# Output, up and down projection of a two-layer model in one block, output rows stored directly

**Trace summary.** How to read it: one execution, slowest core, us unless ns; L and a number is a source line. 1 busy time by engine, 2 the same in 40 slices (tenths; PEclk the granted TensorE clock), 3 DMA queues, 4 the chain that set the end, 5 groups by cost and what they waited for, 6 DMA issues and landing times. The chain is left out here.

```text
span 4286.5 us, 56514 instructions
## 1 busy us (share of the span) xinstructions
PE 3762.9 (88%) x22236; PEld 3202.8 (75%) x22236; DVE 1953.8 (46%) x3830; ACT 1288.1 (30%) x2903; POOL 418.6 (10%) x296
## 2 busy tenths in 40 slices
PE   5999698697888999989979978968797989999996
PEld 4888577445667999977768867854465789998775
DVE  3233577664444333335532446776443533332454
ACT  2111255452222221123331114545322322111333
POOL 0035100002100000000001530010120100000000
PEclk9999799798989999999989989988798989999998
DMA  7344312306332222255443531231353222222654
GB/s 241 117 140 164 98 56 64 99 7 246 120 133 71 74 63 72 74 186 192 165 164 105 172 124 60 66 85 53 127 199 110 104 62 75 61 74 74 225 186 168
DMA packets 299836, 500.77 MB, mean 117 GB/s; under 512 B 67141, under 2 KB 226533, under 8 KB 294912
## 3 DMA queue, kind: packets, MB, share of 16 engines
q1 hardware_dynamic: 294299, 421.83, 30.6%
q0 software_dynamic: 4608, 67.11, 3.9%
q10 hardware_dynamic: 656, 8.13, 0.6%
HBM read 391.13 MB, written 125.40 MB: 121 GB/s over the span
## 5 line engine op out<-in xcount | busy, mean ns | idle before, releaser
L1020 PE MATMUL ps<-h_hi,fu_hi 128*128 128x344 f32 x2112 | 682.0, 323 | 18.9 <-DVE fu_lo L1065 18.9
L1022 PE MATMUL ps<-h_hi,fu_lo 128*128 128x344 f32 x2112 | 678.0, 321 | 0.0
L1021 PE MATMUL ps<-h_lo,fu_hi 128*128 128x344 f32 x2112 | 676.8, 320 | 0.0
L561 PE MATMUL ps<-zi_whi,h_hi 128*128 128x468 f32 (+1 forms) x1152 | 433.4, 376 | 53.6 <-DVE zi_wlo L642 53.6
L1020 PEld LDWEIGHTS ps<-h_hi,fu_hi 128*128 128x128 f32 x2112 | 398.4, 189 | 22.5 <-DVE fu_lo L1065 19.7
L1022 PEld LDWEIGHTS ps<-h_hi,fu_lo 128*128 128x128 f32 x2112 | 400.0, 189 | 0.0
L1021 PEld LDWEIGHTS ps<-h_lo,fu_hi 128*128 128x128 f32 x2112 | 398.5, 189 | 0.0
L565 PE MATMUL ps<-zi_wlo,h_hi 128*128 128x468 f32 (+1 forms) x1024 | 384.7, 376 | 0.0
L566 PE MATMUL ps<-zi_whi,h_lo 128*128 128x468 f32 (+1 forms) x1024 | 384.5, 376 | 0.0
L1214 PE MATMUL ps<-fd_whi,fd_fhi 128*128 128x512 f32 x704 | 279.6, 397 | 41.3 <-DVE fd_flo L1302 40.6
L561 PEld LDWEIGHTS ps<-zi_whi,h_hi 128*128 128x128 f32 x1152 | 217.9, 189 | 83.3 <-DVE h_lo L638 38.4
(11 more groups left out here) (633 smaller groups left out, 7018.7 us busy)
## 6 DMA issues: line engine op xcount, KB each, us to landing
w_ahead<-w_ffn_down SPq DMA_DIRECT2D x44, 1024.0 KB, 5.6
z<-zi_z SPq DMA_DIRECT2D x112, 234.0 KB
zi_h<-z SPq DMA_DIRECT2D x64, 384.0 KB, 4.6
f_all<-fu_f SPq DMA_DIRECT2D x44, 516.0 KB, 3.4
w_ahead<-w_ffn_gate SPq DMA_DIRECT2D x44, 512.0 KB, 4.7
w_ahead<-w_ffn_up SPq DMA_DIRECT2D x44, 512.0 KB, 5.9
fd_raw<-w_ffn_down SPq DMA_DIRECT2D x22, 1024.0 KB, 5.5
zi_raw<-w_in SPq DMA_DIRECT2D x24, 936.0 KB, 5.4
```

The costliest lines, as they stand in the source:

```text
L561: nc.tensor.matmul(out, rows_hi, w_hi[:, i % 2, k, c0], start=(k == 0), stop=False)
L1020: nc.tensor.matmul(out, w_hi[f % 2][:, j, k, :], h_hi[:, k, seg], start=(k == 0), stop=False)
L1021: nc.tensor.matmul(out, w_hi[f % 2][:, j, k, :], h_lo[:, k, seg], start=False, stop=False)
L1022: m = nc.tensor.matmul(out, w_lo[f % 2][:, j, k, :], h_hi[:, k, seg], start=False, stop=(k == KD - 1))
```

**Timings so far.**

| | us |
|---|---|
| time, median of 3 runs (lowest to highest) | 4290.7 (4288.41 to 4297.17) |
| span of the profiled execution | 4286.5 |
| TensorE matmul busy in the span | 3762.9 (88%) |
| VectorE busy | 1953.8 (46%) |
| ScalarE busy | 1288.1 (30%) |
| up projection, first of three matmul lines (L1020) | 682.0 |
| down projection, first of three matmul lines (L1214) | 279.6, idle before it 41.3 |

**Computes.**

```python
y = jnp.concatenate([y_ret, y_ml, y_gdn, y_nsa], axis=-1).astype(dt)
x = x + _rmsnorm(y @ prm['w_out'][l], prm['norm_post_mix'][l])
h2 = _rmsnorm(x, prm['norm_pre_ffn'][l])
gate, ffn_conv = _causal_dwconv(st['ffn_conv'], h2 @ prm['w_ffn_gate'][l], prm['ffn_conv_w'][l])
f = (jax.nn.gelu(gate, approximate=True) * (h2 @ prm['w_ffn_up'][l])) @ prm['w_ffn_down'][l]
x = x + _rmsnorm(f, prm['norm_post_ffn'][l])
```

**Modification.**

`project_out`, `ffn_up` and `ffn_down` become one function, `dense`, with one block and one clear at its end. Buffers are laid out by hand at fixed addresses, so that those of a later part lie over those of an earlier one. The six units of the first up tile are ordered by token segment (gate and up of a segment together) in PSUM banks of their own, and the ninth tile's transposes stand between the fourth and fifth unit. The split of the first up weights stands in the loop of the output projection; the first two splits of the down projection and its first loads stand in the last up tile. Each stored row tile goes to `x_cur` and to the output, in both layers, and the copy at the end of the program is dropped.

```diff
-                    project_out(kit, env, io, l, h_hi, h_lo, ahead)
-                    kit.next_stage()
-                    ffn_up(kit, env, io, l, h_hi, h_lo, ahead)
-                    kit.next_stage()
-                ffn_down(kit, env, io, l, NextNorm(nc, c, "fd", 3), ahead)
+                    dense(kit, env, io, l, h_hi, h_lo, ahead, over)
             kit.next_stage()
-        with nc.Block() as b:
-            @b.sync
-            def _(sp):
-                st = Loads(sp, S("st"))
-                st(io["y_prompt"][0], x_cur[0:SEQ, :])
-                st(io["y_sample"][:, 0, :], x_cur[SEQ:TOK, :])
-                st.all_in()
...
+        UNITS = [(0, j, s) for s in range(3) for j in range(2)] + [(f, j, s) for f in range(1, NF) for j in range(2) for s in range(3)]
+        FIRST_BANK = {(0, 0): 6, (1, 0): 2, (0, 1): 3, (1, 1): 0, (0, 2): 1, (1, 2): 4}
+        def bank(f, j, s):
+            return FIRST_BANK[j, s] if f == 0 else (6 * f + 3 * j + s) % NBK
...
# sync
+                    if f == NF - 1:
+                        sp.wait_ge(S("summed"), 6 * (NF - 1))
+                        for pp in range(RING):
+                            load_f(pp)
+                        load_w(RING - 1)
...
                     sp.dma_start(x_cur[rows(t, height(t)), :], xt[0:height(t), t]).then_inc(S("x_stored"), 16)
+                    out = io["y_prompt"][0, rows(t), :] if t < NT else io["y_sample"][:, 0, :]
+                    sp.dma_start(out, xt[0:height(t), t]).then_inc(S("x_stored"), 16)
...
# tensor
                     if t:
                         turn_x(t - 1)
-                turn_x(TT - 1)
...
                 for f in range(NF):
+                    pe.wait_ge(S("u_low"), f + 1)
+                    for _, j, s in UNITS[6 * f:6 * f + 6]:
+                        if f == 0:
+                            if (j, s) == (0, 1):
+                                pe.wait_ge(O("h_low"), 6)
+                            elif (j, s) == (0, 0):
+                                pe.wait_ge(O("h_low"), 3)
+                            elif (j, s) == (0, 2):
+                                turn_x(TT - 1)
+                                pe.wait_ge(O("h_low"), TT)
+                            elif (j, s) == (1, 0):
+                                pe.wait_ge(O("y_scaled"), TT - 1)
+                            elif (j, s) == (1, 1):
+                                pe.wait_ge(O("y_scaled"), TT)
+                        if before[f, j, s] is not None:
+                            up_wait(pe, *before[f, j, s])
...
# scalar, end of a turn i of the output projection
+                    if i == TT - 1:
+                        act.wait_ge(O("y_turned"), TT)
+                        up_high(0)
...
# scalar, behind the read of gate segment s of up tile f
+                        if f == NF - 1 and s < 2:
+                            high(s)
...
# vector, end of a turn i of the output projection
+                    if i == TT - 1:
+                        dve.wait_ge(O("mixed"), TT - 1)
+                        up_low(0)
...
# vector, ahead of the convolution of up tile f
+                    if f == NF - 1:
+                        low(0)
+                        low(1)
...
-        kit.clear(env["down_ahead"])
+        kit.clear(env["out_ahead"], env["up_ahead"], env["down_ahead"])
```

More of the change, by code:

```diff
@@ L103, in next_stage, with clear @@
         self.sems, self.stage_ctx = {}, ExitStack()
-    def clear(self, kept=None):
-        if kept is not None:
-            self.nc.gpsimd.sem_clear(kept)
+    def clear(self, *kept):
+        for x in kept:
+            self.nc.gpsimd.sem_clear(x)
         self.nc.gpsimd.sem_clear(range(min(self.nums), max(self.nums) + 1))
@@ new lines, in dense @@
+        ogb = o_at("po_gb", [P, D])
+        ogT = o_at("po_gT", [P, KD])
+        oss = o_at("po_ss", [P, 6, TT])
+        over_hi = Place(nc, f_at.at)
+        up_hi0 = f_at("fu_hi0", [P, 2, KD, P], F32R)
+        up_lo0 = f_at("fu_lo0", [P, 2, KD, P], F32R)
+        up_hi1 = f_at("fu_hi1", [P, 2, KD, P], F32R)
+        up_lo1 = f_at("fu_lo1", [P, 2, KD, P], F32R)
+        up_hi, up_lo = [up_hi0, up_hi1], [up_lo0, up_lo1]
+        up_raw = [ahead[:, 2 * q:2 * q + 2].rearrange("p j (k n) -> p j k n", k=KD) for q in range(2)]
@@ new lines, in dense @@
+        side = f_at("fu_side", [P, NF, 19])
+        g = f_at("fu_g", [P, 2, 2 + TOK])
+        cv = f_at("fu_c", [P, 2, TOK])
+        fo = f_at("fu_f", [P, 4, TOK])
+        over_rows = Place(nc, f_at.at)
+        rows_in = f_at("fu_rin", [19, DFF])
+        rows_out = f_at("fu_rout", [10, DFF])
+        fr = over_rows("fd_f", [P, RING, 2, MOST * P])
+        third = over_hi("fd_raw", [P, 2, D])
+        w_hi = f_at("fd_whi", [P, 2, D], F32R)
+        w_lo = f_at("fd_wlo", [P, 2, D], F32R)
+        f_hi = f_at("fd_fhi", [P, 2, MOST * P], F32R)
@@ new lines, in dense, with O, two_banks, turned @@
+        f_lo = f_at("fd_flo", [P, 2, MOST * P], F32R)
+        ss = f_at("fd_ss", [P, 3, TT])
+        N = NextNorm(nc, c, "fd", 3, over)
+        xt = N.xt
+        gb, junk, low_y = over("fd_gb", [P, D]), over("fd_j", [P, D]), over("fd_low", [NB, D])
+        def O(name):
+            return S("o_" + name)
+        def two_banks(q):
+            return ps[:, q:q + 2, :].rearrange("p a n -> p (a n)")
+        def turned(q):
+            return ps[:, q:q + 2, :].rearrange("p a (k n) -> p (a k) n", k=4)
@@ new lines, in number, with up_wait, f_stored @@
+        def number(f, j, s):
+            return 2 * s + j if f == 0 else 6 * f + 3 * j + s
+        def up_wait(eng, f, j, s):
+            eng.wait_ge(S("up_read" if j else "gate_read"), 3 * f + s + 1)
+        before = {}
+        for n, unit in enumerate(UNITS):
+            same = [u for u in UNITS[max(0, n - 12):n] if bank(*u) == bank(*unit)]
+            before[unit] = same[-1] if same else None
+        def f_stored(eng, f):
+            eng.wait_ge(S(f"f_stored{f % 4}"), 16 * (f // 4 + 1))
@@ L1164, in _, with load_y, load_x @@
             def _(sp):
+                def load_y(t):
+                    if t >= 2:
+                        sp.wait_ge(O("y_turned"), t - 1)
+                    sp.dma_start(oy[:, t % 2], y_mix[rows(t), :]).then_inc(O(f"y_in{t % 2}"), 16)
+                def load_x(t):
+                    if t >= 2:
+                        sp.wait_ge(O("x_normed"), t - 1)
+                        sp.wait_ge(O(f"x_stored{t % 2}"), 16 * (t // 2))
+                    sp.dma_start(ox[:, t % 2], x_cur[rows(t), :]).then_inc(O(f"x_in{t % 2}"), 16)
@@ new lines, in load_out_w, with load_first_up @@
+                def load_out_w(k):
+                    sp.wait_ge(O("w_low"), k - 3)
+                    sp.dma_start(ahead[:, k % 4], io["w_out"][ds(l, 1), k * P:k * P + P, :]
+                                 .rearrange("a p n -> (a p) n")).then_inc(O(f"w_in{k % 4}"), 16)
+                def load_first_up(f):
+                    sp.wait_ge(O("w_low"), 6 + 2 * f)
+                    for j, name in enumerate(("w_ffn_gate", "w_ffn_up")):
+                        sp.dma_start(ahead[:, 2 * f + j].rearrange("p (k n) -> p k n", k=KD), io[name][ds(l, 1), :, f * P:f * P + P]
+                                     .rearrange("a (k p) n -> p (a k) n", p=P)).then_inc(env["up_ahead"], 16)
@@ new lines, in _ @@
+                load_y(0)
+                load_y(1)
+                gains = Loads(sp, O("gains_in"))
+                gains(ogb[:], io["norm_post_mix"][ds(l, 1), :].rearrange("a n -> (a n)").partition_broadcast(P))
+                gains(ogT[:], io["norm_pre_ffn"][ds(l, 1), :].rearrange("a (k p) -> p (a k)", p=P), slow=True)
+                sp.wait_ge(env["first_copies"], FIRST_COPIES)
+                load_x(0)
+                for k in range(4, KD):
+                    load_out_w(k)
+                load_x(1)
@@ new lines, in _, with load_up @@
+                load_first_up(0)
+                load_first_up(1)
+                for t in range(TT):
+                    if t + 2 < TT:
+                        load_y(t + 2)
+                    sp.wait_ge(O("x2_ready"), t + 1)
+                    sp.dma_start(x_cur[rows(t), :], ox[:, t % 2]).then_inc(O(f"x_stored{t % 2}"), 16)
+                    if t + 2 < TT:
+                        load_x(t + 2)
+                def load_up(f):
+                    sp.wait_ge(S("u_low"), f - 1)
+                    for j, name in enumerate(("w_ffn_gate", "w_ffn_up")):
+                        sp.dma_start(up_raw[f % 2][:, j], io[name][ds(l, 1), :, f * P:f * P + P]
+                                     .rearrange("a (k p) n -> p (a k) n", p=P)).then_inc(S(f"u_in{f % 2}"), 16)
@@ new lines, in _ @@
+                for q in range(2):
+                    sp.wait_ge(O(f"x_stored{q}"), 16 * ((TT + 1 - q) // 2))
+                for f in range(NF):
+                    if f + 2 < NF:
+                        load_up(f + 2)
+                    else:
+                        load_down(f + 2 - NF)
```

(226 more changed lines are left out.)

471 lines of the change are left out of this document (87 added, 384 removed).

**Forecast.** TensorE was taken to bound the kernel inside up tiles and stand still between stages. Gains of 27 (output to up), 28 (up to down) and 15 us (end) sum to 70: 4290.7 - 70 = 4221 us, 8 in 10 between 4206 and 4242.

**Outcome.** Change in run time: -1.6%.

| | before | after |
|---|---|---|
| time, median of 4 runs, us | 4291.2 (4288.4 to 4297.2) | 4223.1 (4219.7 to 4227.2) |
| ratio to before, 95% interval | | 0.9841 [0.9821, 0.9861] |
| span of the profiled execution, us | 4286.5 | 4219.4 |

A forecast was written before the change was run, and what follows sets the result against it.

The forecast's parts named there:

- Output to up projection: Last output matmuls through first up tile: 45.1 us falls to 28.6 plus 3; gain 13.5 us per layer, 27 in all.
- the 15.2 us that were forecast: First up tile: TensorE runs four of the six units at 3.8 us each while the ninth norm proceeds.
- the last two units: End of the first up tile, behind the wait for the ninth norm: two units at 3.8 us each.
- The 4.4 us: First up tile, behind the ninth tile's transposes: TensorE waits some 4.4 us for the last norm's three operations.
- the 3 us: Second up tile: 3 us added because it reuses early a bank that the first tile's convolution frees late.
- 28.6: Output to up hand-over after the change: four units, transposes of about 1 us, 4.4 us wait, two units; 28.6 us.
- Up to down projection: Between up and down: 13.14 us idle and about 2 us of low clock; gain 14 us per layer, 28 in all.
- The end: Program end: stores from the tiles run under matmuls, the norm's last store ends the kernel; gain 15 us, once.
- The way to slower: Up tiles: new bank order stalls TensorE 3 us in each of 44, 126 us more, 4347 us; held unlikely, slower 0.02.

**Why the prediction was right.**

The forecast was 4221 us, between 4206 and 4242, with three gains: 27 us where the output projection hands over to the up projection, 28 us where the up projection hands over to the down projection, 15 us at the end, 70 in all. Measured were 4223.1 us, 67.6 less than the 4290.7 that it started from. All three gains came where they were placed: in the traces 26.7 us, 31.6 us and 13.8 us. That the sum came within 3 us is in part luck, because sizes inside it that were off cancelled, and because code that wasn't changed took 5.5 us more in this pair of traces.

**The main cause.** TensorE stood still between the stages, waiting for a norm, for loads and for operand splits; the change runs that work beside its matmuls, and it lets the output rows leave beside them too. From the last output matmul to the end of the first up tile it took 46.4 us before and 30.3 after, between the up and the down projection TensorE stood still for 13.4 us before and not at all after, and the end took 21.7 us before and 7.9 after. From the first transposes of the output projection to the last of the norm this makes 28.5 us in layer 0 and 30.2 in layer 1. TensorE's busy time is nearly the same, 3762.9 and 3760.3 us.

**Output to up projection, forecast 13.5 us per layer.** From the start of the last output matmul to the end of the first up tile it took 46.4 and 45.8 us before, 30.3 and 30.1 after. The other up tiles then took 3.2 and 1.8 us more, about the one stall of 2.2 us, forecast as 3, for a bank that is freed behind the first tile's convolution. Net 12.9 and 13.8 us. The steps: the first four of the tile's six units (24 matmuls each) took the 15.2 us that were forecast; the wait behind the ninth tile's transposes was 3.66 us, forecast as 4.4; the last two units took 9.37 us where 7.6 were forecast. That term was mis-sized: behind those 3.66 us of standing TensorE, the granted clock of the next 9.37 us was 0.82, between the full 2.4 GHz and the lower 1.2 GHz, and 18% of the stretch, 1.7 us, was lost by it. The forecast counted the low clock before (0.89 in the first up tile) as a loss that goes, and none after. The 4.4 us and the 3 us were not worked out from any row, and both came out some 0.8 us shorter; together they make up for most of the 1.8 us. The forecast's own terms add to 28.3 us, where 28.6 is written.

Which part of the change gives this was shown by undoing it. With the three gate units, then the three up units, all behind the ninth norm, in the merged block, the hand-over took 39.4 to 40.9 us in four layers of two executions: the order by token segments is worth about 10 us, less the stall of 2.2. With the split of the first up weights put back too, it took 43.4 and 43.9, and the first up matmul came 3.0 us later: the early split is worth about 3 us. What is left to the 46.4 and 45.8 of before, 2 to 3 us, goes with the merge itself; in the trace before, ACT stood 2.7 us at the barrier there.

**Up to down projection, forecast 14 us per layer.** TensorE stood still for 13.4 and 13.5 us before and for nothing after. With only the splits put back behind the last up tile it stood still for 3.4 us, with the loads put back too for 10.1 and 10.2. So of 13.4 us the late loads were 6.7, the splits 3.4, and the barrier with the wait for stores in front of it 3.3. The forecast read 13.1 us of waiting and 2 us for the low clock behind it, and put down 14. The second part is less sure than the first: the down projection took 296.7 and 297.0 us before, 296.0 and 292.9 after, and between 292.8 and 296.0 in the eight layers of the four executions without a gap. TensorE stands still for 20 us within it before and after, so its length goes with the granted clock, 0.97 and 0.96 before, 0.96 and 0.98 after. With the gap this makes 14.0 us in layer 0 and 17.6 in layer 1.

**The end, forecast 15 us.** From the last transpose to the end it took 21.7 us before and 7.9 after. With the direct stores alone, put into the kernel before, it took 7.5 us and the kernel took 4278.0 us, 12.8 less; the down projections stayed at 297 us, so the additional stores hide there.

**The way to slower** that was named, a stall of 3 us in each of the 44 up tiles, didn't come: there is one stall of 2.2 us in a layer, in the second up tile, and TensorE waits for no bank in the twenty tiles behind it.

**What the traces don't settle.** Code that wasn't changed took 11.5 us more ahead of the output projection in layer 0 and 6.0 us less ahead of that in layer 1. Over eight traces this part lay between 2332.6 and 2344.1 us, so this is spread between executions, and a saving of 70 us and one of 73 can't be told apart by the time. The spread goes with TensorE's clock: with the first down loads and splits put back, the four executions had spans of 4235.4 us at a mean granted clock of 0.946, 4247.3 at 0.944, 4253.1 at 0.943 and 4251.0 at 0.942, and the profiled one was the first of these. With the old order of the units the profiled execution was the shortest of four too (4230.3 us at 0.946, the others 4242.8 to 4246.4 at 0.941 and 0.942). So part of the distance between a median and its trace is the clock of the execution that was profiled; what sets it is not shown.

The page "DMA: Bandwidth & Descriptors" of the Trainium skill (section "Rules for kernel authors") advises to issue a DMA early and to wait for it late, so that its fixed cost overlaps; the traces agree, with 10.1 us of gap for late loads against 3.4 for early ones.

**What to carry to other kernels.**

Where a busy engine hands over from one stage to the next, write down what its first instruction of the next stage waits for, link by link; each link that needs nothing of the last tile (weights, their splits, loads of earlier results) can run beside that tile, and a barrier by itself was the smallest part here, about 3 us at a hand-over. Where the first work of the next stage needs only part of the rows, order it by rows, and give it banks that the last tile has let go; then look for the stall that such an order leaves in the tile behind it. Compare such changes by cutting the traces at the same instructions: here the unchanged stages differ by over 10 us between executions, more than most of the parts that were to be told apart.

**What the runs showed of the hardware.**

One and the same stop of TensorE was followed by different clocks. In six layers of three executions with the new order of units, TensorE stood still for 3.66 us ahead of the last two units of the first up tile; behind it the granted clock was 0.82, 0.83, 0.82, 0.73, 0.72 and 0.82, and the two units took 9.4, 9.2, 9.4, 10.2, 10.4 and 9.3 us, where two units without a stop take 7.6. Where they took over 10 us, the stall for a bank behind them was 0.8 and 0.7 us and not 2.2, so a part of the loss is hidden. With the first down splits put back alone, TensorE stood still for 3.12 us in both layers, and the clock behind it was 1.00 in layer 0 and 0.83 in layer 1 (stretch, length, busy us (instructions) by engine, granted clock, DMA):

```profile
1852.40:1862.00 9.60, 9.58 (x42) 7.97 (x43) 3.17 (x4) 2.59 (x4) 0.00 (x0) 1.00 0.45 162
3929.80:3939.50 9.70, 9.69 (x36) 7.91 (x37) 3.16 (x4) 1.47 (x2) 0.00 (x0) 0.83 0.44 160
```

So what a stop of this size costs is not settled by one layer of one trace. The page "TensorE: Matmul & The Clock Gate" of the Trainium skill (section "What's actually happening") says that the throttled clock is the default and that activity lifts it; the trace agrees: in the kernel after, the granted clock is 0.82 in the 9.37 us of matmuls right behind the stop and 1.00 in the stretch that follows.

The same operation on POOL, a power of one column, took 0.54 us or 1.45 us. In the kernel after, the timeline of POOL beside a subtraction on DVE, which ran from 1333.32 for 1.22 us:

```profile
1333.48 1.45 POOL L1201 TENSOR_TENSOR po_ss<-po_ss,mhalf 128x1 f32<-128x1 f32 x1 [4.03 <-DVE po_ss L1240]
```

It ended 0.4 us behind the subtraction; with DVE idle it took 0.54 us. The page "GPSIMD Engine Reference" of the Trainium skill (section "1. Specifications") says that GpSimd's interfaces to SBUF are shared with VectorE, with contention from instructions with two SBUF inputs; the subtraction has two, and the 0.9 us more agree, though no run here moved it away. Which of the two begins first seems to matter: in the same trace, in the norm beside the down projection, such a power began at 2066.50, a subtraction with two SBUF inputs 0.16 us later, and the power took 0.54 us. The long power lies in the second norm of eight of the nine tiles of the output projection, where the subtraction begins 0.16 us ahead of it. The next tile's matmuls run beside it, except in the ninth tile before the change, where TensorE waited for that norm.
